# First expert layer: the shared expert's four jobs behind the pair numbered 13 in place of the pair numbered 25

## The edit

The order of the jobs of the first layer is changed: the four shared jobs stand around pair 20, behind pair 13, where they stood around pair 26, behind pair 25. The order of the pairs among themselves stays.

```diff
-ORDERS = ((0, 1, 6, 7, 17, 8, 9, 18, 10, 11, 19, 12, 13, 20, 2, 3, 21, 4, 5, 22, 14, 15, 23, 16, 24, 25, SHARED, SHARED, 26, SHARED, SHARED, *range(27, 32)),
+ORDERS = ((0, 1, 6, 7, 17, 8, 9, 18, 10, 11, 19, 12, 13, SHARED, SHARED, 20, SHARED, SHARED, 2, 3, 21, 4, 5, 22, 14, 15, 23, 16, 24, 25, 26, *range(27, 32)),
           (0, 1, SHARED, SHARED, *range(2, 32)))
```

## What the kernel has to compute

```python
def moe_ffn(h, w_router, e_bias, w_gate, w_up, w_down, s_gate, s_up, s_down):
    scores = jax.nn.sigmoid((h @ w_router).astype(jnp.float32))
    _, idx = lax.top_k(scores + e_bias.astype(jnp.float32), TOP_K)
    ...
    def expert_block(args):
        tok, e = args
        xb = h_pad[tok]
        a = jax.nn.silu(xb @ w_gate[e]) * (xb @ w_up[e])
        return a @ w_down[e]
    ...
    routed = jnp.zeros((n_tok + 1, d), h.dtype).at[slot_tok].add(y)[:n_tok]
    shared = (jax.nn.silu(h @ s_gate) * (h @ s_up)) @ s_down
    return routed + shared
```

## The kernel as it stood

| what | value |
|---|---|
| median of 3 runs | 3036.62 us (3032.39 to 3036.74) |
| the profiled execution's own time | 3030.21 us |
| its span in the profile | 3028.4 us |
| TensorE (PE) matmul busy, whole span | 2696.1 us (89%) |
| median time from issue to landing, gate-and-up slot of the first layer | 20.2 us |
| the same, down slot | 17.5 us |

### One profiled run, no edit

The page is one execution under the profiler, slowest core; times in us unless marked ns, Lnnn a source line. Parts: engine busy times, 40 slices in busy tenths (PEclk is TensorE's granted clock), DMA queues, the critical chain, the costliest instruction groups (busy, mean ns, idle before and its releaser), DMA issues. The chain is left out here.

```text
span 3028.4 us, 42771 instructions
## 1 busy us (share of the span) xinstructions
PE 2696.1 (89%) x16652; PEld 1827.1 (60%) x16652; DVE 1279.3 (42%) x2144; ACT 927.7 (31%) x1460; POOL 164.8 (5%) x145
## 2 busy tenths in 40 slices
PE   6788899999996699699988959989889989898898
PEld 5666543343342486455444438877558878697687
DVE  3455422211113734422222156558546465545554
ACT  2153111111111323111111135436435454434553
POOL 0000101221003110000000000000100000000000
PEclk8899699999998799799999979999989999999899
DMA  9835899999987434589999955333345445241541
GB/s 367 322 132 225 326 423 425 402 382 409 426 367 297 178 99 188 226 331 411 424 424 424 424 221 213 126 117 139 125 159 202 164 183 205 97 167 57 222 194 76
DMA packets 112217, 779.75 MB, mean 257 GB/s; under 512 B 28264, under 2 KB 29896, under 8 KB 59688
## 3 DMA queue, kind: packets, MB, share of 16 engines
q1 hardware_dynamic: 90936, 718.87, 59.0%
q0 software_dynamic: 12432, 35.75, 3.1%
q10 hardware_dynamic: 8672, 22.71, 1.9%
HBM read 740.47 MB, written 42.63 MB: 259 GB/s over the span
## 5 line engine op out<-in xcount | busy, mean ns | idle before, releaser
L3327 PE MATMUL psum<-second_x_both,ffn_up_hi 128*128 128x512 f32 x1408 | 508.1, 404 | 22.6 <-DVE ffn_up_lo L3443 22.6
L3329 PE MATMUL psum<-second_x_both,ffn_up_lo 128*128 128x256 f32 x1408 | 399.5, 284 | 0.0
L3327 PEld LDWEIGHTS psum<-second_x_both,ffn_up_hi 128*128 128x128 f32 x1408 | 269.3, 191 | 90.6 <-DVE ffn_up_lo L3443 24.1
L3329 PEld LDWEIGHTS psum<-second_x_both,ffn_up_lo 128*128 128x128 f32 x1408 | 270.7, 192 | 1.4
L1727 PE MATMUL psum<-experts_ahead_ring_up,ln_ahead_ln_vec 128*64 128x512 f32 x1056 | 234.7, 597 | 0.0
L3409 DVE TENSOR_TENSOR ffn_up_lo<-second_ring_up,ffn_up_hi 128x4096 fp32r<-128x4096 f32 x40 | 177.0, 4425 | 110.0 <-ACT ffn_up_hi L3365 110.0
L1727 PEld LDWEIGHTS psum<-experts_ahead_ring_up,ln_ahead_ln_vec 128*64 128x64 f32 x1056 | 73.1, 137 | 137.9 <-issue 137.2
L2093 DVE TENSOR_TENSOR experts_gated<-experts_silu,psum 128x256 f32<-128x256 f32 (+1 forms) x57 | 21.3, 373 | 313.6 <-ACT experts_silu L1878 313.6
L3365 ACT ACTIVATE ffn_up_hi<-second_ring_up 128x4096 fp32r<-128x4096 f32 x40 | 144.6, 3614 | 1.2 <-DMA second_ring_up<-in_ffn 1.2
L1753 PE MATMUL psum<-experts_ahead_ring_down,experts_gated_t 128*64 128x512 f32 x528 | 127.1, 625 | 18.3 <-issue 17.4
L3340 PE MATMUL psum<-ffn_down_hi,ffn_gated_hi 128*128 128x512 f32 x352 | 138.2, 393 | 0.0
(11 more groups left out here) (661 smaller groups left out, 5011.5 us busy)
## 6 DMA issues: line engine op xcount, KB each, us to landing
experts_ahead_ring_up<-in_experts SPq DMA_DIRECT2D x65, 2048.0 KB, 20.2
moe_ring_up<-in_experts SPq DMA_DIRECT2D x65, 2048.0 KB, 20.7
second_ring_up<-in_ffn SPq DMA_DIRECT2D x44, 2048.0 KB, 9.3
experts_ahead_ring_down<-in_experts SPq DMA_DIRECT2D x65, 1024.0 KB, 17.5
moe_ring_down<-in_experts SPq DMA_DIRECT2D x65, 1024.0 KB, 16.0
second_ring_down<-in_ffn SPq DMA_DIRECT2D x44, 1024.0 KB, 4.9
second_ring_up<-in_attn_w_qkv SPq DMA_DIRECT2D x9, 2048.0 KB, 7.7
results<-ln_ahead_scale_shift ACTq DMA_DIRECT2D x33, 512.0 KB, 10.7
```

The lines of the kernel that those rows point to most:

```text
L3327: nc.tensor.matmul(psum[:, 2 * m + kind, :], up_hi[:, j, k, at], x_both[:, k, :, :].rearrange("p a n -> p (a n)"), start=k == 0, stop=False)
L3329: last = nc.tensor.matmul(psum[:, 2 * m + kind, 0:LAT], up_lo[:, j, k, at], x_both[:, k, 0, :], start=False, stop=k == KD - 1)
```

## Expected

TensorE and the DMA engines were taken as close limits, the binding one depending on the pair. 25 us of DMA time lost less 13 lost before gave 12 us later: 3048 us, range 3032 to 3064.

## Timing with the edit

New time over old: 1.0072, so slower.

| | kernel before | changed kernel |
|---|---|---|
| median | 3035.64 us (4 runs) | 3054.97 us (4 runs) |
| ratio to before, 95% interval | | 1.0072 (1.006 to 1.0084) |
| profiled execution, span | 3028.4 us | 3053.1 us |
| end of the stage's last down products (line 1753) | 933.4 us | 955.1 us |

The change costs 19 us by the medians, 22 us by the ratio of the runs. In the two traces the end of the stage moves by 21.7 us, which is nearly all of the 24.7 us between the spans.

The account below looks back on a forecast made before the run.

Parts of the forecast that it names:

- the change adds no work and only moves a stock of loaded weights: In the first layer's jobs: no work removed or added; four shared jobs, some 48 us, fill the ring for later pairs.
- the ring was empty at the old place: Before, shared jobs meet an empty ring, with a wait and full DMA at 780 us; DMA slackens only at 860 us.
- the last pairs would wait for weights: From pair 22 on, DMA needs about 230 us against TensorE's 182; the deficit of 48 exceeds the ring.
- the sign and place forecast: Slower, chance 0.65, with all of the delay at the stage's end, which every later stage waits for.
- about 25 us of DMA time is lost: At the new place, shared jobs and pairs 2 to 5 offer some 64 us of lead; the ring holds 40 us.
- 13 us of losses in the kernel before: All DMA time lost in this stage with the old order, some 13 us, subtracted from the new order's loss.
- The forecast of 12 us: Net delay at the stage's end: 25 - 13 = 12 us later.
- The strongest way to the other side: Ring filled early carries its lead past 700 us, sparing about 6 us of waits: 3031 us; faster had chance 0.12.

## Afterwards

### Why the prediction was right, and which term was too small

The main cause: the shared jobs load almost nothing, so the transfers under them are a stock for later pairs, and in the new place the ring, the set of on-chip slots that weights are loaded into ahead of use, was too full to take it. No load was issued for 54 us there, the changed kernel had moved 7.8 MB less by 900 us, and TensorE waited 18.8 us ahead of the up products of the last pairs. With half of the weights of pairs 26 to 31 left unloaded, those waits went and the kernel took 3033.3 us, as fast as before (ratio 0.9985); the same halving left the kernel before unmoved (ratio 1.0001). The same 19 MB left out of the six pairs in and right behind the shared jobs, in the changed kernel, left it at 3052.4 us: transfer time that is saved there finds no room in the ring. So it is shown that the late waits are for weights and that the ring was full at the new place. How far its fullness sets their length is argued from the traces of four orders, as no ring of another depth was run.

- That the change adds no work and only moves a stock of loaded weights was right: the shared products cost 28.1 + 14.6 us in either place.
- That the ring was empty at the old place was right. In the kernel before the DMA engines ran at 427 GB/s from 800 to 860 us, through most of the shared jobs, and then slackened to a busy share of 0.75 and 0.81. An empty ring was not enough, though: with the four jobs in a row behind pair 14, where the kernel before had waited 4.4 us for weights, the kernel took 3051.3 us. By that run it also counts that the old place is among the pairs of one full job at the end. That run put the four jobs in a row too, but at the new place a row in place of two and two gained nothing (3061.2 us).
- That the last pairs would wait for weights, as a pair of one full job needs 17 us of transfer and 12.5 us of TensorE, was right: their up products began 16.5 us apart in the changed kernel and 11.5 us apart in the kernel before, 1 us less than the 12.5. The measured shift of 19.3 us (21.7 at the end of the first layer's jobs in the traces) has the sign and place forecast.
- The step that was mis-sized is the term "about 25 us of DMA time is lost". It took the ring as nearly empty when the shared jobs came, with 40 us of room. The trace has the DMA engines full only until about 605 us, some 30 us into these jobs, and 28 + 8 = 36 us lost from 600 to 700 us. The other term, 13 us of losses in the kernel before, measured 3 + 9 = 12 us (busy share of the DMA engines 0.95 over 640 to 700 us, 0.78 over 860 to 900). The forecast of 12 us was their difference. With 36 in place of 25 the sum is 24 us, close to the 21.7 measured. Such a sum is rough, and the nearness is in part luck: counted from 560 to 900 us, the order with the four jobs behind pair 14 loses 20 us, 7 more than the kernel before, and its stage ended 12.9 us later.
- The strongest way to the other side, that the ring filled early would spare the waits after 700 us, was half true and not enough: the waits of 4.4 and 3.7 us at 731 and 785 us did shrink, to 0.4 us at 790, but one of 7.3 us came at 827 and six more behind it.
- A finer reading made after the result, that the slot held by the shared expert across pair 20 makes the loss, was wrong: with the four jobs in a row the queue stood 11 us less, yet the kernel took 3061.2 us, no better than the 3055.0 of the changed kernel.

The Trainium skill's page "HBM Reference" (section Specifications (TRN2)) says that a core streaming alone reaches about 425 GB/s, above its share of the domain. This trace agrees: 423 to 430 GB/s in each 20 us window of the changed kernel from 720 to 940 us, where the DMA share was 1.00 or more.

### What to carry to other kernels

Of the four orders run here, the best has the jobs that compute without loading where the prefetch ring is empty and among the jobs that load longer than they compute. A wait for weights beside full DMA engines shows a candidate for such a place, and no more: behind pair 14 there was one of 4.4 us, and the four jobs put there in a row still cost 15.6 us against the kernel before. Compare such orders by the bytes moved up to a fixed time, and not by the length of one stall: with the stall of the load queue 11 us shorter the kernel was no faster. And traffic that is cut where the ring is full buys next to nothing: the same 19 MB less was worth 2.6 us, not clear of noise, in six pairs at the full ring, and 21.7 us in the last six.

### What the runs showed of the hardware that was not expected

A wait for weights could cost more than its length. In the changed kernel the up products of a full job took 9.17 us after an idle time of 4.57 us, and 7.09 us after one of 2.33 us; the granted clock, from windows over these two groups, was 0.77 and 1.00, that is, the first ran in part at the lower level of 1.2 GHz:

```profile
872.20:881.40 9.20, 9.20 (x34) 3.16 (x36) 0.00 (x0) 0.01 (x1) 0.00 (x0) 0.77 1.03 434
888.40:895.40 7.00, 7.00 (x32) 2.56 (x32) 0.00 (x0) 0.00 (x0) 0.00 (x0) 1.00 1.03 431
```

Over the three slow groups among the last pairs, 9.17, 9.11 and 8.65 us, that is 5.7 us more than at 7.09 us each, beside their 14.9 us of idle time. The length of the wait alone does not tell which: with the shared jobs behind pair 14, a group took 8.79 us after a wait of only 2.16 us (clock 0.81 from 912 to 921 us), and with the weights of six middle pairs halved, one took 7.09 us after a wait of 3.09 us. The Trainium skill's page "TensorE: Matmul & The Clock Gate" (section HAM oscillation) describes waits for DMA after which the array starts again at the lower clock. The three slow groups agree: the granted clock over them was 0.77, 0.77 and 0.82.
